# State-space responses with the chunks stationary, attention tiles in the order 3, 2, 0, 1, and the experts' last bias added by token

### Which function is being tuned?

```python
# attention of the first block: 8 heads of 64 (for 512 tokens the mask is the sum of three dilated patterns)
s = jnp.einsum('bchnqd,bchnkd->bchnqk', qb, kb) * (HEAD_DIM ** -0.5)
p = jnp.exp(s - mx)
o = jnp.einsum('bchnqk,bchnkd->bchnqd', p, vb) / den[..., None]
...
# GLA of the second block: 4 heads, keys of 64, values of 128, chunks of 64 tokens
scores = jnp.where(causal, jnp.einsum('bhnik,bhnjk->bhnij', q_dec, k_inv), 0.0)
o_intra = jnp.einsum('bhnij,bhnjv->bhniv', scores, v)
delta = jnp.einsum('bhnjk,bhnjv->bhnkv', k_to_end, v)
...
o_inter = jnp.einsum('bhnik,bhnkv->bhniv', q_dec, S_prev)
...
# S5: 32 groups of 16 channels, 64 complex states each
_, _, xr, xi = lax.associative_scan(combine, (a_re, a_im, bu_re, bu_im), axis=1)
y = (jnp.einsum('btgp,ghp->btgh', xr, c_re) - jnp.einsum('btgp,ghp->btgh', xi, c_im) + d * uf)
y = jax.nn.gelu(y.reshape(B_, T_, S5_WIDTH))
return y * jax.nn.sigmoid(y @ glu_w + glu_b)
...
# experts: blocks of 128 rows, each block with the weights of one expert
act = (up + 1.0) * (g * jax.nn.sigmoid(SWIGLU_ALPHA * g))
return act @ w_down[e] + b_down[e]
...
out = jnp.zeros((N + 1, D_), f32).at[tok_buf].add(yb * w_buf[:, None])[:N]
```

### Which lines change?

- S5 responses: the chunks (inputs, then the states at the chunks' starts) are now the stationary operand, 64 columns wide, and the response matrices move. Two groups at a time go to the two column halves of the array. The result is turned by 64 products with the identity on chip in place of the store and load through DRAM; GELU reads the turned result from PSUM. The states are written shifted by one chunk, with a zero in front.
- GLA: scores, increments and outputs go in pairs of heads and halves; the increments stand ahead of the S5 responses; S5's turns stand between the outputs; the transposes of the normalised rows alternate with the gate's products. Two of the weight splits move forward, between the steps of the decay's logarithm and sum.
- Attention: the tiles go in the order 3, 2, 0, 1, the scores are made two heads at a time, and eight of the modulation's products are spread over each 9 heads, not over each 10.
- Experts: the bias of the down product leaves the loop (two matmuls per block and a selection by GpSimd). After the loop the gates are laid out by expert for each token, turned, and multiplied by the table of biases; the first step of the final sum reads the result from PSUM.

```diff
+TILES = (3, 2, 0, 1)
+def head(n):
+    return TILES[n // HEADS], n % HEADS
...
+            split_high(early[1] + 6)
             act.wait_ge(S("gla_abs"), 1)
             step(af(g_b, g_b, ACT.Exp, scale=-1.0))
             af(g_b, g_b, ACT.Ln, bias=1.0).then_inc(S("gla_log"), 1)
+            split_high(early[1] + 7)
             act.wait_ge(S("gla_cum"), 1)
             step(af(g_e, g_b, ACT.Exp, scale=-1.0 / TAU))
             af(g_t, g_b, ACT.Exp, scale=1.0 / TAU).then_inc(S("gla_exp"), 1)
-            split_high(early[1] + 6)
             for i in range(NT):
                 out_of(("gv", i), af(gv[:, i, :], full(act, ("gv", i)), ACT.Copy))
-            split_high(early[1] + 7)
...
-                for par_ in range(2):
-                    bank = full(act, ("Y", par_, q8))
-                    dst = s5_y.rearrange("p (q r) c -> p q r c", r=2)[:, q8 * 8:(q8 + 1) * 8, par_, :]
-                    out_of(("Y", par_, q8), af(dst, bank.rearrange("p (q c) -> p q c", q=8), ACT.Copy))
-            for par_ in range(2):
-                for q8 in range(2):
-                    copied(act, ("Y", par_, q8))
-            yd = y_dram.rearrange("(g h) (j c) -> j h g c", h=SC, j=SL)
-            for j in range(SL):
-                act.dma_start(yd[j], s5_y[j * SC:(j + 1) * SC, :, :]).then_inc(S("y5_stored"), 16)
+                for b in range(2):
+                    bank = full(act, ("Y", q8, b))
+                    for h in range(2):
+                        half = slice(SNC * h, SNC * (h + 1))
+                        dst = s5_y[half, 2 * q8:2 * q8 + 2, :].rearrange("p m (j z c) -> p (m j) z c", j=SL, z=2)
+                        dst = dst[:, :, :, (b + h) % 2 * SC:((b + h) % 2 + 1) * SC]
+                        for m in range(2):
+                            ins = af(dst[:, m * SL:(m + 1) * SL], bank[half, m * 2 * P:(m + 1) * 2 * P]
+                                     .rearrange("p (z j c) -> p j z c", z=2, c=SC), ACT.Copy)
+                    out_of(("Y", q8, b), ins)
+            for m in range(4):
+                bank = full(act, ("yt", m))
+                ins = af(yT[:, m, :], bank, ACT.Gelu_apprx_tanh)
+                out_of(("yt", m), ins)
+            for m in range(4):
+                copied(act, ("yt", m))
+            act.sem_inc(S("y5_gelu"), 1)
...
+            split_low(early[1] + 6)
             dve.wait_ge(S("gla_log"), 1)
             step(tt(g_t, g_t, g_b, ALU.add))
             step(scan(g_b[:, 0, :], chunk_go[:], g_t[:, 0, :], 0.0, ALU.mult, ALU.add))
             scan(g_b[:, 1, :], chunk_go[:], g_t[:, 1, :], 0.0, ALU.mult, ALU.add).then_inc(S("gla_cum"), 1)
+            split_low(early[1] + 7)
...
+            flat_k = lambda x: x.rearrange("p i k -> p (i k)")
+            step(nc.vector.memset(gate_row, 0.0))
+            step(tt(gate_pick, over(e_f, 1, NT * TOPK), over(flat_k(top_e[:]), 2, NE), ALU.is_equal))
+            step(tt(gate_pick, gate_pick, over(flat_k(gate[:]), 2, NE), ALU.mult))
+            step(nc.vector.tensor_reduce(gate_row[:, :, 0:NE], gate_pick.rearrange("p (i k) e -> p i e k", k=TOPK), AX.X, ALU.add))
+            cp(gate_row[:, :, SS:SS + NE], gate_row[:, :, 0:NE]).then_inc(S("gate_rows"), 1)
             for i in range(NT + 1):
                 if i < NT:
                     dve.wait_ge(S(f"y_in{i}"), 16 * TOPK)
-                    step(ts(ff[:, i, :], y_pick[TOPK * i], gate[:, i, 0:1], None, ALU.mult))
+                    dve.wait_ge(S("bias_rows"), i + 1)
+                    step(stt(ff[:, i, :], y_pick[TOPK * i], gate[:, i, 0:1],
+                             ps[:, bias_bank[i]:bias_bank[i] + 2, :].rearrange("p n d -> p (n d)"), ALU.mult, ALU.add))
...
-            for n in range(3):
+            for n in range(2):
                 scores(n)
             for n in range(NT * HEADS):
-                if n + 3 < NT * HEADS:
+                if n % 2 == 0 and n + 2 < NT * HEADS:
+                    scores(n + 2)
                     scores(n + 3)
-                if n % 10 < KD and n < 10 * NADA:
-                    modulate(n // 10, n % 10)
+                if n % 9 < KD and n < 9 * NADA:
+                    modulate(n // 9, n % 9)
                 turn_probs(n)
                 if n:
                     values(n - 1)
                 if n >= HEADS and n % HEADS == 2:
-                    turn_rows(n // HEADS - 1)
+                    turn_rows(TILES[n // HEADS - 1])
...
-            pe.wait_ge(S("s5_states"), 1)
-            for q8 in range(2):
-                pe.wait_ge(S("s5_in_2" if q8 else "s5_in"), 16)
+            for pair in range(2):
+                banks = [take(("gd", pair, cp_)) for cp_ in range(2)]
+                for z in range(NCH // 2):
+                    for cp_, hh in ((0, 0), (1, 1), (0, 1), (1, 0)):
+                        h, rows = 2 * pair + hh, slice(CH * cp_, CH * (cp_ + 1))
+                        if 2 * z + cp_ < NCH - 1:
+                            ins = mm(banks[cp_][GDK * hh:GDK * (hh + 1), z * GDV:(z + 1) * GDV],
+                                     g_endr[rows, z, h * GDK:(h + 1) * GDK], gv[rows, z, h * GDV:(h + 1) * GDV],
+                                     start=True, stop=True)
+                            if (z, cp_, hh) in ((NCH // 2 - 1, 0, 1), (NCH // 2 - 2, 1, 0)):
+                                done(("gd", pair, cp_), ins)
+            def responses(q8, b):
                 wt = s5_w[q8][:, 0:PIECE].rearrange("p (r q n) -> p r q n", r=2, n=P)
                 wr = s5_w[q8][:, PIECE:].rearrange("p (q r n) -> p q r n", r=2, n=P)
-                for par_ in range(2):
-                    half = slice(SS * par_, SS * (par_ + 1))
-                    bank = take(("Y", par_, q8))
-                    for x in range(8):
-                        q = 8 * q8 + x
-                        mm(bank[:, x * SNC:(x + 1) * SNC], wt[:, par_, x, :], s5_u[:, 2 * q + par_, :],
-                           start=True, stop=False)
-                        for ri in range(2):
-                            ins = mm(bank[:, x * SNC + 1:(x + 1) * SNC], wr[half, x, ri, :],
-                                     s5_v[ri][half, q, 0:SNC - 1], start=False, stop=(ri == 1))
-                    done(("Y", par_, q8), ins)
-            for pair in range(2):
-                for cp_ in range(2):
-                    bank = take(("gd", pair, cp_))
-                    rows = slice(CH * cp_, CH * (cp_ + 1))
-                    for c in range(cp_, NCH - 1, 2):
-                        for hh in range(2):
-                            h = 2 * pair + hh
-                            ins = mm(bank[GDK * hh:GDK * (hh + 1), (c // 2) * GDV:(c // 2 + 1) * GDV],
-                                     g_endr[rows, c // 2, h * GDK:(h + 1) * GDK], gv[rows, c // 2, h * GDV:(h + 1) * GDV],
-                                     start=True, stop=True)
-                    done(("gd", pair, cp_), ins)
+                bank = take(("Y", q8, b))
+                places = [(h, x) for x in range(4) for h in range(2)]
+                o = lambda h, x: bank[SNC * h:SNC * (h + 1), x * P:(x + 1) * P]
+                group = lambda h, x: 8 * (2 * q8 + x // 2) + 4 * h + 2 * (x % 2) + (b + h) % 2
+                for h, x in places:
+                    g = group(h, x)
+                    mm(o(h, x), s5_u[:, g, :], wt[:, g % 2, g // 2 % 8, :],
+                       start=(x == 0), stop=True, skip_group_check=True)
+                for ri in range(2):
+                    for h, x in places:
+                        g = group(h, x)
+                        half = slice(SS * (g % 2), SS * (g % 2 + 1))
+                        ins = mm(o(h, x), s5_v[ri][half, g // 2, :], wr[half, g // 2 % 8, ri, :],
+                                 start=False, stop=True, skip_group_check=True)
+                done(("Y", q8, b), ins)
+            def turn_responses(m):
+                for b in range(2):
+                    copied(pe, ("Y", m // 2, b))
+                bank = take(("yt", m))
+                for j in range(SL):
+                    for h in range(2):
+                        half = slice(SNC * h, SNC * (h + 1))
+                        ins = mm(bank[half, j * SNC:(j + 1) * SNC], s5_y[half, m, j * SNC:(j + 1) * SNC], ident[half, half],
+                                 start=True, stop=True)
+                done(("yt", m), ins)
+            def gla_out(i):
+                banks = [take(("go", i, par_)) for par_ in range(2)]
+                o = lambda par_, hh: banks[par_][:, hh * GDV:(hh + 1) * GDV]
+                for hh in range(2):
+                    for par_ in range(2):
+                        h = 2 * hh + par_
+                        mm(o(par_, hh), g_sT[:, h, i * P:(i + 1) * P], gv[:, i, h * GDV:(h + 1) * GDV],
+                           start=(hh == 0), stop=True, skip_group_check=True)
+                for hh in range(2):
+                    for par_, x in ((0, 0), (1, 1), (0, 1), (1, 0)):
```

(118 more changed lines are left out.)

109 lines of the change are left out of this document (51 added, 58 removed).

### Where does the old version spend its time?

How to read it: one execution, slowest core, us unless ns; L and a number is a source line. 1 busy time by engine, 2 the same in 40 slices (tenths; PEclk the granted TensorE clock), 3 DMA queues, 4 the chain that set the end, 5 groups by cost and what they waited for, 6 DMA issues and landing times.

```text
span 2339.2 us, 28720 instructions
## 1 busy us (share of the span) xinstructions
PE 2186.1 (93%) x10446; PEld 1787.6 (76%) x10446; DVE 1699.7 (73%) x1453; ACT 1291.9 (55%) x1182; POOL 290.3 (12%) x223
## 2 busy tenths in 40 slices
PE   6998989999989898879999999999999999999991
PEld 6774678888877685768888888888888888888871
DVE  5945353232354505579999999999999999999994
ACT  5244353232252203437777777777777777777761
POOL 1020000000000002051211211111112111111112
PEclk9998999999999956879999999999999999999996
DMA  5479322222235212269999999999999999999974
GB/s 187 170 220 378 123 75 91 90 99 100 90 126 136 90 42 80 108 189 366 378 390 375 376 388 375 381 386 373 389 377 370 394 375 380 382 375 386 383 302 189
DMA packets 177386, 613.02 MB, mean 262 GB/s; under 512 B 22960, under 2 KB 23856, under 8 KB 173456
## 3 DMA queue, kind: packets, MB, share of 16 engines
q1 hardware_dynamic: 149200, 542.28, 62.1%
q0 software_dynamic: 13344, 44.75, 5.7%
q10 hardware_dynamic: 14784, 25.17, 3.2%
HBM read 570.05 MB, written 42.11 MB: 262 GB/s over the span
## 4 chain that ended last, share of the span: by engine, by line
PE 85%; DVE 9%; ACT 2%; issue 2%; DMA 1%; POOL 0%; DVEq 0%; ACTq 0%; POOLq 0%
PE ps L1941 24%; PE ps L1943 23%; PE ps L1942 23%; PE ps L2342 2%; PE ps L2230 1%; PE ps L2325 1%; PE ps L2334 1%; PE ps L2076 1%; PE ps L2114 1%; PE ps L2227 1%; PE ps L2279 1%; DMA plain<-in_ada_w 1%; PE ps L2094 1%; DVE scr L1530 1%; DVE split L1240 1%
## 5 line engine op out<-in xcount | busy, mean ns | idle before, releaser
L1941 PE MATMUL ps<-split,spare 128*128 128x512 f32 x872 | 341.4, 392 | 0.9 <-DVE spare L1822 0.9
L1942 PE MATMUL ps<-split,spare 128*128 128x512 f32 x872 | 341.1, 391 | 0.0
L1943 PE MATMUL ps<-split,spare 128*128 128x512 f32 x872 | 341.0, 391 | 0.0
L1749 DVE TENSOR_TENSOR split<-scr,split 128x2048 fp32r<-128x2048 f32 x140 | 317.4, 2287 | 28.2 <-ACT split L1082 28.1
L1082 ACT ACTIVATE split<-scr 128x2048 fp32r<-128x2048 f32 x140 | 264.2, 1910 | 74.7 <-PE ps L1943 73.8
L1240 DVE TENSOR_TENSOR split<-ring,split 128x2048 fp32r<-128x2048 f32 x54 | 123.5, 2290 | 199.0 <-ACT split L799 198.9
L1941 PE MATMUL ps<-actT,spare 128*128 128x512 f32 (+1 forms) x484 | 185.1, 382 | 18.8 <-DVE actL L1207 18.8
L799 ACT ACTIVATE split<-ring 128x2048 fp32r<-128x2048 f32 x54 | 103.1, 1909 | 171.5 <-PE ps L1943 161.2
L1941 PEld LDWEIGHTS ps<-split,spare 128*128 128x128 f32 x872 | 164.9, 189 | 36.7 <-DVE spare L1822 1.6
L1942 PEld LDWEIGHTS ps<-split,spare 128*128 128x128 f32 x872 | 164.7, 189 | 35.3
L1943 PEld LDWEIGHTS ps<-split,spare 128*128 128x128 f32 x872 | 164.7, 189 | 34.9
(11 more groups left out here) (451 smaller groups left out, 4408.5 us busy)
## 6 DMA issues: line engine op xcount, KB each, us to landing
scr<-in_exp_w_gu SPq DMA_DIRECT2D x208, 1024.0 KB, 9.7
ring<-in_exp_w_gu SPq DMA_DIRECT2D x72, 1024.0 KB, 6.6
scr<-in_exp_w_down SPq DMA_DIRECT2D x72, 1024.0 KB, 11.5
ring<-in_exp_w_down SPq DMA_DIRECT2D x68, 1024.0 KB, 10.5
plain<-in_ada_w SPq DMA_DIRECT2D x24, 1024.0 KB, 8.2
ring<-in_w_in SPq DMA_DIRECT2D x18, 1024.0 KB, 6.4
y_slots<-scr ACTq DMA_DIRECT2D x35, 512.0 KB, 7.6
ring<-in_w_ff_in SPq DMA_DIRECT2D x16, 1024.0 KB, 5.3
```

Source lines behind the costliest of these rows:

```text
L1749: tt(r32(low), raw(o % RAW), high, ALU.subtract).then_inc(S("low"), 1)
L1941: mm(o, stat[0], mov[0], start=start, stop=False)
L1942: mm(o, stat[0], mov[1], start=False, stop=False)
L1943: return mm(o, stat[1], mov[0], start=False, stop=stop)
```

### How long did it take before?

| quantity | value |
|---|---|
| median time of 3 runs | 2342.49 us (2341.07 to 2343.41) |
| profiled execution, its own time | 2341.05 us |
| span of the profiled execution | 2339.2 us |
| mean granted TensorE clock | 0.946 |
| TensorE (PE) busy | 2186.1 us, 93% |
| VectorE (DVE) busy | 1699.7 us, 73% |
| ScalarE (ACT) busy | 1291.9 us, 55% |
| GpSimd (POOL) busy | 290.3 us, 12% |
| HBM | 570.05 MB read, 42.11 MB written |
| chain of waits | PE 85%, DVE 9%, ACT 2%, issue 2%, DMA 1% |

### What happened to the run time?

The edit saved 4.4% of the run time.

The changed kernel takes 2239.72 us, median of 4 runs (2238.55 to 2245.24), against 2342.95 us of the kernel before; the ratio is 0.9558 with a 95% interval of 0.9537 to 0.9578. That is 103 us less, where 58 were forecast. The profiled execution took 2245.24 us, the slowest of the four; its span is 2243.5 us.

The account below looks back on a forecast made before the run. TensorE was taken to set the pace almost everywhere, its matmuls being 85% of the chain of waits. State-space and GLA stage, attention and expert loop gave 2342 - 41 - 5 - 12 = 2284 us, 8 times in 10 between 2266 and 2306.

Parts of the forecast that it names:

- the price of a response: State-space and GLA stage: 0.2 to 0.3 us for each new 64-column response, 19 to 29 us in all.
- The 64 turns: State-space stage: turns on chip that replace the trip through DRAM, priced at 7 us.
- the GLA outputs: State-space and GLA stage: reordering these outputs was to give some 4 us.
- The part that held 41 us in the forecast: State-space and GLA stage: cheaper responses with turns, vanished waits and reordered GLA outputs, together about 41 us less.
- The rivals for the clock: Old responses: the idle 10.67 us before, or a long stretch of small products, lowers the clock; no chance given.
- The pairs: S5 responses: two at a time run on the two column halves; the opposite case was that the halves don't overlap.
- The waits: State-space and GLA stage: 10.67 us for a weight split, 4.96 for GLA states, 4.23 before the gate should go.
- The expert loop: Two selection matmuls per block go: 14.5 us at most, 12 us taken because DMA may hold some back.
- The new bias rows: After the expert loop: they were to fit under the last gathers.
- Attention: Long tile first puts more TensorE work beside the modulation weights; 5 us less taken.
- the short heads at the end: End of attention: short heads hang on latency; in the unfavourable case this end costs 8 us.

### Why was the prediction right in its direction and wrong in its size?

The forecast was 2284 us with 2266 to 2306 us around it; the kernel takes 2239.72 us.

**The main cause.** More than half of the gain comes from one stretch, from the first S5 response to the second output product: it took 110.1 us before and takes 47.4 us now, 62.6 of the 95.7 us between the two profiled executions. Before, the granted clock was 0.50 (1.2 GHz) from 824 us to about 914 us, with TensorE busy 48.00 of 48.00 us in the responses; now it is 1.00 throughout the stretch. In the responses the cause of the low clock was their form: float32 products that loaded 128 columns of weights and moved 64, the three of a group one after another. With that form put back alone into the changed kernel, the clock fell to 0.50 again, the stretch took 86.3 us and the kernel 2284.48 us, 45 us more (about 3 us of it between the two measurements and not the edit's). So 38.8 of the 62.6 us are the form of the responses with the clock that it brings, and 23.8 us are the rest: the GLA's pairs and order, the result turned on chip, the waits.

What held the clock at 0.50 from 872 to 914 us, behind the old responses, is not shown. With only the old responses put back it rose again among the turns and the GLA outputs, so they alone did not hold it. The old form and order of the GLA outputs and the idle time around them (4.96 and 4.23 us) are left, and were not tried apart.

**The step that failed** was the price of a response. The forecast tacitly kept the clock near 0.5 of that stretch for the new products, without a reason, and priced them at 0.2 to 0.3 us by the GLA increments, which had run at that clock (4.17 us before; the 28 take 1.94 us now). They took 11.6 us / 96 = 0.12 us. At the lower clock that would be about 0.21 us by the ratio of the old triples, 1.66 / 0.94 us: inside the forecast's range. So what failed was the clock, and not the price of the form and its pairs at the lower clock. A triple is the three products of one group of channels. The 51 us of the old responses come apart by measured triples and passes: 32 triples at the full-clock 0.94 us are 30 us, so 21 us was clock; the new form without pairs takes 16 us, so 14 us was the form; pairs bring it to 11.6 us, another 4.4 us. The same low clock was kept for what stands behind the responses. The 64 turns, taken at 7 us, cost 4.0 us; the GLA outputs, taken to give 4 us, went from 21.5 us (881.31 to 902.80 us) to 9.7 us (814.75 to 826.47 us less 2.01 us of turns between them), of which by the same ratio some 9 us are clock, an estimate. The part that held 41 us in the forecast, from attention's end to the second output product, gave 74 us. The 41 is itself added up short: its terms, 20 for the responses, 19.9 for the waits and 4 for the GLA outputs, make 44 us.

**The rivals for the clock fell.** With only the two weight splits moved forward in the kernel before, TensorE was busy ahead of the responses (30.00 of 30.00 us, clock 1.00, then 0.67 us idle), and the clock still fell to 0.53 in them: 2332.63 us, against 2346.17 us on the same chip. With the new responses done four times over, 50 us of small products stayed at 1.00 (2281.82 us). With the new responses made one column half after the other, so without pairs, the clock stayed at 1.00 in them too (2252.09 us). What in the old form counts was not taken apart: the loads of 128 columns, the few columns moved, or the order, in which the three products of a group follow each other into the same place. The Trainium skill, page "TensorE: Matmul & The Clock Gate", section "Why this matters for your kernels", advises to keep TensorE busy without gaps for the full clock. This case's trace shows that this is not enough: 48.00 of 48.00 us busy at 0.50. The measurement decides.

**The pairs.** That two products on different column halves share the array was right: a quarter of the responses takes 2.91 us with pairs and 3.98 us without. The Trainium skill, the same page, section "Part 3: Packing small matmuls — row/col tiling", says that products in distinct column groups run concurrently; the traces agree, though the gain of 3.98 / 2.91 = 1.37 is well short of two.

**The waits** were read rightly: the 10.67 us for a split, the 4.96 us for the GLA states and the 4.23 us at the gate all went. Two new ones on VectorE, 3.08 us in the GLA outputs, for normalised rows, and 2.87 us at the second output product, for the S5 output, were not foreseen; they leave 13.9 us of the 19.9 us won.

**The expert loop** was forecast at 12 us less, with the weights' transfers holding back part of 14.5 us. No holding back shows: a turn went from 35.84 to 35.38 us at 386 GB/s where it had been 384, and the loop gave 14.7 us. The new bias rows were said to be free; their matmuls are (they end near 2201 us, the first gathered rows are there at 2209 us), but the first step of each tile's sum is now a multiplication with an addition and takes 1.28 us in place of 0.75 us, and the end came 1.8 us later against the last store. The operand in PSUM is not what it pays for: the sum's other steps, the same operation on SBUF alone, take 3.93 us for three, 1.31 us each. Alone this part took the kernel before from 2342.48 to 2328.64 us.

**Attention** was forecast at 5 us and gave 8.6 us. The mechanism was right: with the tiles back in the order 0, 1, 2, 3 TensorE waited 12.3 us for the modulation's weights in place of 4.1 us, and the short heads at the end did cost something, 5.9 us of waits for ScalarE at the scores in place of 3.3 us. But by the start of the first output product the order is worth only 4.8 of the 8.6 us in the trace (10.5 us by the medians of the kernels); the kernel before had waited 6.7 us for these weights, not 12.3.

**What stays open.** The profiled executions differ by 95.8 us in their own times, the medians by 103.2 us; the changed kernel's profiled execution was its slowest of four. Those 7 us are not placed. The cause of the low clock behind the old responses, from 872 to 914 us, stays open as well.

### What carries over to other kernels?

Before you price new matmuls by old ones of the same stretch, look at the granted clock there and ask whether the products being removed are what holds it down; if they may be, price the new ones at both levels. A TensorE that is busy all the time can still run at half its clock: when both operands can be stationary, try the narrow one there, so that each product loads few columns and moves many; which of the two counts was not taken apart here. Repeating the new products a few times is a cheap way to see whether they hold the clock.

### What did the runs show of the hardware?

- A full TensorE at half clock. Float32 products that load 128 columns and move 64, in unbroken succession, brought the granted clock from 1.00 to 0.50 in four kernels (the three products of a group went from 0.94 to 1.66 us together), with or without an idle stretch ahead (10.67 us in the kernel before, none with the old form put back into the changed one); products that load 64 and move 128 held 1.00 for 50 us.
- The clock rose again under 32 small turns with the identity between two runs of the old form (a product's two records took 0.43 us behind them, 0.69 us ahead), and fell once more when that form came back.
- In the kernel before, the GLA outputs behind the responses stayed at 0.50 although they had another form; with their heads in pairs, and the responses in the new form ahead of them, they ran at 1.00. With their heads in pairs behind the old responses the clock rose among them: four products took 2.07 us and the next four 1.16 us.
- The DMA queues' share read 1.00 in the loop at 384 GB/s, and yet 1.3% shorter turns were served at 386 GB/s without a wait of TensorE; in attention (177 to 196 us of the kernel before) a share of 1.02 went with 420 GB/s.
- On VectorE a float32 multiplication with an addition, 128x1024, took 1.28 us with the added operand in PSUM and 1.31 us (3.93 us for three) with all operands in SBUF; the multiplication alone took 0.75 us.
